# A YOCO step (RWKV-7 layer, then latent attention) with the rotary halves produced by extra projection columns instead of moved by DMA, and the decode rows of the output product accumulated in one PSUM row group

**Profiler page.** The page is one execution under the profiler, slowest core; times in us unless marked ns, Lnnn a source line. Parts: engine busy times, 40 slices in busy tenths (PEclk is TensorE's granted clock), DMA queues, the critical chain, the costliest instruction groups (busy, mean ns, idle before and its releaser), DMA issues.

```text
span 1198.9 us, 25675 instructions
## 1 busy us (share of the span) xinstructions
PE 1074.1 (90%) x11515; PEld 790.0 (66%) x11515; DVE 513.7 (43%) x919; ACT 304.5 (25%) x569; POOL 105.7 (9%) x138
## 2 busy tenths in 40 slices
PE   2688999999999999999787797999999699999993
PEld 0467878778686877778463283788674567675573
DVE  0594355453545555453645926111202354443104
ACT  2113222222323212322301113222222244443011
POOL 0002001110101001110102411000010001000010
PEclk9799999999999999999997898899999799999887
DMA  8501022120303022130405238111223222423001
GB/s 340 208 1 71 2 75 72 39 108 3 145 2 141 6 74 73 30 117 3 195 20 215 112 140 330 40 65 73 94 78 81 72 89 98 167 104 128 0 1 72
DMA packets 18398, 110.48 MB, mean 92 GB/s; under 512 B 7016, under 2 KB 9840, under 8 KB 12272
## 3 DMA queue, kind: packets, MB, share of 16 engines
q1 hardware_dynamic: 11024, 84.59, 18.8%
q0 software_dynamic: 2304, 20.97, 4.8%
q10 hardware_dynamic: 4960, 3.27, 0.9%
HBM read 102.30 MB, written 5.19 MB: 90 GB/s over the span
## 4 chain that ended last, share of the span: by engine, by line
PE 75%; DVE 12%; issue 3%; ACT 2%; DMA 0%; ACTq 0%; DVEq 0%
PE pj L950 18%; PE bk L1054 10%; PE pj L1372 7%; PE pj L1302 5%; PE pj L1421 3%; PE pj L1298 3%; PE bk L1473 2%; PE bk L1401 2%; PE bk L883 2%; PE bk L1457 1%; PE bk L1458 1%; PE bk L1015 1%; PE bk L1120 1%; PE pj L1486 1%; PE bk L1091 1%
## 5 line engine op out<-in xcount | busy, mean ns | idle before, releaser
L950 PE MATMUL pj<-XM,ring 128*128 128x260 f32 x1024 | 253.8, 393 | 0.9 <-DVE XM L1714 0.9
L950 PEld LDWEIGHTS pj<-XM,ring 128*128 128x128 f32 x1024 | 185.7, 190 | 40.3 <-issue 12.1
L1054 PE MATMUL bk<-arena,ring 64*64 64x64 f32 x2560 | 92.6, 222 | 6.3 <-DVE arena L1790 5.5
L1054 PEld LDWEIGHTS bk<-arena,ring 64*64 64x64 f32 x2560 | 81.7, 136 | 24.8 <-issue 15.8
L1372 PE MATMUL pj<-XM,ring 128*128 128x260 f32 x352 | 79.2, 388 | 0.0
L1372 PEld LDWEIGHTS pj<-XM,ring 128*128 128x128 f32 x352 | 67.9, 193 | 10.6
L1796 DVE TENSOR_TENSOR arena<-arena,bk 128x512 f32<-128x512 f32 x40 | 27.5, 688 | 108.0 <-PE bk L1054 108.0
L883 PE MATMUL bk<-ring,cT 128*9 128x512 f32 x240 | 36.8, 716 | 21.0 <-DMA ring<-in_ada 21.0
L1928 DVE TENSOR_SCALAR arena<-bk 128x512 f32<-128x512 f32 x4 | 2.8, 692 | 94.0 <-PE bk L1325 65.0
L1771 DVE TENSOR_TENSOR ring<-bk,arena 128x512 f32<-128x512 f32 x32 | 22.1, 689 | 37.2 <-PE bk L1015 36.5
L825 ACT ACTIVATE arena<-bk,arena 128x128 f32<-128x128 f32 (+3 forms) x32 | 16.9, 528 | 82.6 <-DVE arena L2016 61.3
(11 more groups left out here) (338 smaller groups left out, 1801.8 us busy)
## 6 DMA issues: line engine op xcount, KB each, us to landing
ring<-in_ada SPq DMA_DIRECT2D x16, 2048.0 KB, 8.3
ring<-in_w_in SPq DMA_DIRECT2D x8, 2048.0 KB, 7.3
ring<-in_b_w_in SPq DMA_DIRECT2D x3, 2048.0 KB, 14.4
R<-in_xT SPq DMA_DIRECT2D x2, 2080.0 KB, 14.1
ring<-in_w_out SPq DMA_DIRECT2D x2, 2048.0 KB, 8.2
out_y<-R SPq DMA_DIRECT2D x4, 520.0 KB, 2.7
XM<-in_Sd SPq DMA_DIRECT2D x1, 2048.0 KB, 17.4
out_wkv_s<-XM SPq DMA_DIRECT2D x1, 2048.0 KB, 7.3
```

What stands on the lines that cost most here:

```text
L950: last = mm(pj[:, s, a, 0:HALF], w[:, e, k, :], XM[:, e, k, a * HALF:(a + 1) * HALF], start=(k == 0), stop=(k == KT - 1))
L1054: last = mm(bk[r, out, b * C:(b + 1) * C], lhsT[r, b, :], rhs_[r, b, :], start=True, stop=True)
```

**Starting point.**

| what | value |
|---|---|
| time, median of 3 runs | 1200.17 us (1198.49 to 1200.74) |
| the profiled execution | 1200.74 us, span in the trace 1198.9 us |
| TensorE (PE) busy | 1074.1 us, 90% of the span |
| VectorE (DVE) busy | 513.7 us, 43% |
| ScalarE (ACT) busy | 304.5 us, 25% |
| share of TensorE in the chain that ended last | 75% |
| mean granted TensorE clock | 0.952 of full speed |

**Computes.**

```python
def rope(x, pos):
    half = x.shape[-1] // 2
    ...
    x1, x2 = x[..., :half], x[..., half:]
    return jnp.concatenate([x1 * cos - x2 * sin, x1 * sin + x2 * cos], axis=-1)

def shared_kv(x, c, pos, ...):
    ...
    kv = h @ kv_w_a                                   # 1024 -> 256 + 64
    return rmsnorm(kv[..., :KV_LORA], kv_a_norm), rope(kv[..., None, KV_LORA:], pos)[:, :, 0]

def mla_mix(h, pos, c_kv, k_pe, k_pos, kv_w_b, w_in, q_norm, w_q, w_out):
    qg = h @ w_in
    q_a, gate = qg[..., :Q_LORA], qg[..., Q_LORA:]
    q = jnp.einsum('btr,rhe->bthe', rmsnorm(q_a, q_norm), w_q)   # 384 -> 8 x (128 + 64)
    q_nope, q_pe = q[..., :QK_NOPE], rope(q[..., QK_NOPE:], pos)
    ...
    return (o * jax.nn.silu(gate)) @ w_out
# both layers end with a product of the 1024-wide rows with a 1024 x 1024 w_out
```

**Change tried.** Three things change. The rotary weights of the queries get a second copy with the 32-column halves of each head swapped (`w_q` has now a second slot, with 4 plain and 4 swapped tiles, in place of `w_qr`), so the queries take 16 groups of six matmuls instead of 12; VectorE reads both products from PSUM and writes the rotated queries, and the eight DMAs are gone. The key projection likewise has 384 columns instead of 320, the last 64 with swapped halves. The four small DMAs to `qz` are issued ahead of the stores of keys and values instead of behind them. The decode rows of the output product (both layers) go to one group of 8 PSUM rows in one sum over k, and are turned back by four transposes of 8 rows.

```diff
@@ -243,7 +243,7 @@
         wr, dot = cutD(HD), cutD(1)
         bst, bag, rsd = cutD(6), cutD(2), cutD(1)
         ydt = cutD(P)
-        orow = shared[:, 1680:1680 + 512]
+        orow = shared[0:NS, 1680:1680 + 512]
         laterow = shared[:, 2192:2192 + 512]
 
         R1g = R1[:, :, :].rearrange("p a b -> p (a b)")
@@ -370,7 +370,6 @@
         s_bd = sem("layer1_projection_by_dve")
         s_qn = sem("q_latent_normed")
         s_uv = sem("uv_loaded")
-        s_qsw = sem("rope_halves_swapped")
         s_pidx = sem("page_rows_ready")
         s_pt = sem("page_table_loaded")
         s_ck = [sem(f"cache_loaded{i}") for i in range(3)]
@@ -408,17 +407,20 @@
 
         LATE = ADA_FIRST + ADA_PAIRS
         stream = [("ada", LATE), ("w_out", 0), ("w_out", 1), ("ada", LATE + 1), ("ada", LATE + 2), ("ada", LATE + 3),
-                  ("b_w_in", 0), ("b_w_in", 1), ("b_w_in", 2), ("kv_w_a", 0), ("w_q", 0), ("w_qr", 0), ("uk", 0)]
+                  ("b_w_in", 0), ("b_w_in", 1), ("b_w_in", 2), ("kv_w_a", 0), ("w_q", 0), ("w_q", 1), ("uk", 0)]
         SI = {key: n for n, key in enumerate(stream)}
         NADA = ADA_GROUPS - LATE
 
         SPL = 4
         NQ_O, NQ_R, NQ_A = 0, KT + 1, 2 * KT + 1
         NQ_O1 = NQ_A + QT
-        B_Q, B_PE, B_K, B_V, B_L = 11, 19, 23, 31, 39
+        B_Q, B_PE, B_K, B_V, B_L = 11, 19, 27, 35, 43
 
         def late_rows(i):
             return pj[:, 1, 0, :] if i == 0 else bk[:, 0, :]
+
+        def rope_slot(u):
+            return pjs[u % 2] if (u - 8) // 2 % 2 == 0 else bk[:, 2 * (u % 2):2 * (u % 2) + 2, 0:HALF]
 
         NSTEP = TT * H
 
@@ -428,7 +430,7 @@
             if name == "ada":
                 return s_wu, g - LATE + 1
             return {"w_out": (s_om, KT) if g else (s_ow, 1), "kv_w_a": (s_kvm, 5), "b_w_in": (s_bm, QT + 4 * g),
-                    "w_q": (s_bm, B_PE), "w_qr": (s_bm, B_K), "uk": (s_bm, B_L + 1)}[name]
+                    "w_q": (s_bm, B_K if g else B_PE), "uk": (s_bm, B_L + 1)}[name]
 
         block = ctx.enter_context(nc.Block())
 
@@ -511,11 +513,6 @@
                     sp.wait_ge(s_dd, 4)
                     sp.dma_start(o["wkv_s"], Sd).then_inc(s_dso, 16)
 
-            sp.wait_ge(s_ba, B_K)
-            for b in range(4):
-                dst, src = slice(b * 32, b * 32 + 32), slice((b ^ 1) * 32, (b ^ 1) * 32 + 32)
-                sp.dma_start(qa[dst], QP[src, 0:QT, :]).then_inc(s_qsw, 16)
-                sp.dma_start(rtmp[dst], QP[src, QT, :]).then_inc(s_qsw, 16)
             for i in range(2):
                 sp.wait_ge(s_dv, NS - 2 + i)
                 sp.dma_start(WO[i], d["b_w_out"][i]).then_inc(s_bw[i], 16)
@@ -715,7 +712,7 @@
 
             def out_rows(layer):
                 act.wait_ge(s_ow, layer + 1)
-                mark(A(orow, bk[:, 3, :], ACT.Identity), s_owa)
+                mark(A(orow, bk[0:NS, 3, :], ACT.Identity), s_owa)
 
             def out_rows_turned(layer):
                 act.wait_ge(s_odt, layer + 1)
@@ -798,9 +795,11 @@
             for t in range(H):
                 act.wait_ge(s_bm, B_Q + t + 1)
                 mark(A(two(QN[:, t, :]), pjs[(B_Q + t) % 2], ACT.Identity), s_ba)
-            for i in range(4):
-                act.wait_ge(s_bm, B_PE + i + 1)
-                mark(A(two(QP[:, i, :]), pjs[(B_PE + i) % 2], ACT.Identity), s_ba)
+            act.wait_ge(s_bd, KT + 4)
+            act.wait_ge(s_zq, 1)
+            for hp in range(2):
+                for e in range(2):
+                    act.dma_start(qz[e * ROPE:(e + 1) * ROPE, e, hp:H:2, :], QP[hp * ROPE:(hp + 1) * ROPE, :, T:N]).then_inc(s_qpd, 16)
 
             base = B_K
             for t in range(H):
@@ -810,11 +809,6 @@
                 act.wait_ge(s_bm, base + H + t + 1)
                 mark(A(VN[:, t // 2, (t % 2) * 512:(t % 2) * 512 + 512], bk[:, t % 2, :], ACT.Identity), s_ba)
             act.wait_ge(s_bm, base + H + 2 * TT + 1)
-            act.wait_ge(s_bd, KT + 4)
-            act.wait_ge(s_zq, 1)
-            for hp in range(2):
-                for e in range(2):
-                    act.dma_start(qz[e * ROPE:(e + 1) * ROPE, e, hp:H:2, :], QP[hp * ROPE:(hp + 1) * ROPE, :, T:N]).then_inc(s_qpd, 16)
             mark(A(qlat, bk[:, 2, 0:2 * H * NS].rearrange("p (a h s) -> p a h s", a=2, h=H), ACT.Identity), s_ba)
 
             def row_exp(n):
@@ -1307,14 +1301,13 @@
 
                 w = out_weights(layer, 0)
                 for k in range(KT):
-                    j = k % 4
-                    last = mm(bk[j * G32:j * G32 + NS, 3, :], src[:, k, T:N], w[:, k, :], start=(k < 4), stop=(k >= 4))
+                    last = mm(bk[0:NS, 3, :], src[:, k, T:N], w[:, k, :], start=(k == 0), stop=(k == KT - 1))
                 last.then_inc(s_ow, 1)
 
             def turn_out_rows(layer):
                 pe.wait_ge(s_owa, layer + 1)
                 for t in range(SPL):
-                    last = mm(bk[:, 3, t * NS:(t + 1) * NS], orow[:, t * P:(t + 1) * P], sel[:, 0:NS], start=True, stop=True)
+                    last = tr(bk[:, 3, t * NS:(t + 1) * NS], orow[:, t * P:(t + 1) * P], ident[0:NS, 0:NS])
                 last.then_inc(s_odt, 1)
 
             def finish_sums(layer):
@@ -1381,7 +1374,7 @@
 
             n = SI[("kv_w_a", 0)]
             arrived(n)
-            kw = ring[:, n % 3, 0:KT * 320].rearrange("p (k e) -> p k e", k=KT)
+            kw = ring[:, n % 3, 0:KT * 384].rearrange("p (k e) -> p k e", k=KT)
             pe.wait_ge(s_hh, 3)
 
             def kv_turn(t):
@@ -1398,7 +1391,7 @@
                 if t >= 2:
                     pe.wait_ge(s_kvn, t - 1)
                 for k in range(KT):
-                    last = mm(bk[0:c, t % 2, 0:320], HK[:, k, t * P:t * P + c], kw[:, k, :],
+                    last = mm(bk[0:c, t % 2, 0:384], HK[:, k, t * P:t * P + c], kw[:, k, :],
                               start=(k == 0), stop=(k == KT - 1))
                 last.then_inc(s_kvm, 1)
                 if t >= 1:
@@ -1407,36 +1400,45 @@
 
 
             pe.wait_ge(s_qn, 1)
-            for u in range(12):
-                n = SI[("w_q", 0) if u < 8 else ("w_qr", 0)]
-                if u in (0, 8):
-                    arrived(n)
-                w = ring[:, n % 3, 0:QT * (D if u < 8 else H * ROPE)].rearrange("p (k e) -> p k e", k=QT)
+            for u in range(16):
+                n = SI[("w_q", u // 8)]
+                arrived(n)
+                w = ring[:, n % 3, 0:QT * D].rearrange("p (k e) -> p k e", k=QT)
+
+                out = pjs[(B_Q + u) % 2] if u < 8 else rope_slot(u)
                 if u < 2:
                     pe.wait_ge(s_bd, KT - 1 + u)
+                elif u < 8:
+                    pe.wait_ge(s_ba, B_Q + u - 1)
+                elif u < 12:
+                    pe.wait_ge(s_ba, B_PE)
+                    pe.wait_ge(s_kvn, 5)
+                    pe.wait_ge(s_kvs, 5)
                 else:
-                    pe.wait_ge(s_ba, B_Q + u - 1)
+                    pe.wait_ge(s_bd, KT + (u - 8) // 2 - 1)
+                e = u if u < 8 else (u - 8) // 2 + 4 * (u % 2)
                 for k in range(QT):
                     for a in range(2):
-                        last = mm(pjs[(B_Q + u) % 2][:, a, :], w[:, k, u % 8 * P:(u % 8 + 1) * P],
-                                  qa[:, k, a * HALF:(a + 1) * HALF], start=(k == 0), stop=(k == QT - 1))
+                        last = mm(out[:, a, :], w[:, k, e * P:(e + 1) * P], qa[:, k, a * HALF:(a + 1) * HALF],
+                                  start=(k == 0), stop=(k == QT - 1))
                 last.then_inc(s_bm, 1)
 
             n = SI[("uk", 0)]
             arrived(n)
             uk = ring[:, n % 3, 0:2048].rearrange("p (a e) -> p a e", a=2)
             ukT = ring[:, n % 3, 2048:4096].rearrange("p (h c) -> p h c", h=H)
+            pe.wait_ge(s_bd, KT + 3)
             for h in range(H):
-                pe.wait_ge(s_ba, B_K + max(h - 1, 0))
+                if h >= 2:
+                    pe.wait_ge(s_ba, B_PE + h - 1)
                 for a in range(2):
                     last = mm(pj[:, h % 2, 0, :], uk[:, a, h * P:(h + 1) * P], ckvT[:, a, 0:T], start=(a == 0), stop=(a == 1))
                 last.then_inc(s_bm, 1)
             pe.wait_ge(s_uv, 16)
-            pe.wait_ge(s_kvn, 5)
-            pe.wait_ge(s_kvs, 5)
+            pe.wait_ge(s_bd, KT + 4)
             for t in range(2 * TT):
                 if t >= 2:
-                    pe.wait_ge(s_ba, B_V + t - 1)
+                    pe.wait_ge(s_ba, B_PE + H + t - 1)
                 for a in range(2):
                     last = mm(bk[:, t % 2, :], ckvT[:, a, (t // 2) * P:(t // 2 + 1) * P],
                               UV[:, a, (t % 2) * 512:(t % 2) * 512 + 512], start=(a == 0), stop=(a == 1))
@@ -1548,7 +1550,7 @@
                         last = mm(bk[:, 1 + a, s * H:(s + 1) * H], o4[:, s, c], wsel[:, s, :], start=False, stop=(s == NS - 1))
                 last.then_inc(s_col, 1)
 
-            pe.wait_ge(s_ba, B_L + 1)
+            pe.wait_ge(s_ba, B_L + 1 - 8)
```

(23 more changed lines are left out.)

**Effect.** Run time went up by 1.6%.

The changed kernel takes 1218.66 us (median; 1217.05 to 1219.83), against 1200.23 us for the kernel before in the same measurement: a ratio of 1.0155, interval 1.0138 to 1.0173, or 18.4 us more. That is slower, as forecast, but 0.66 us above the top of the range and 6 us above the forecast time.

The account below looks back on a forecast made before the run. The prediction took TensorE to set the pace wherever the change acts: 24.5 us added and 12 us removed, net 12.5 us more, gave 1212.5 us, range 1206 to 1218, with a chance of 0.91 for slower.

Parts of the forecast that it names:

- 3 us of higher clock: Start of the attention: about 7 us ran at half speed; without the idle some 3 us come back.
- the 3.6 us that the prediction assumed: Layer 1 decode rows: half clock for 3.6 us, then 5.2 us follow, 8.8 in all, 5.2 more than before.

**Why the direction was right and the size too small.**

The change made the kernel slower because it gives TensorE, which sets the pace at each of the places touched, about 26 us more work and takes 9 us of idle away from it. In the traces that is 10.5 us in the query rotation, 4.2 us in the key projection and 11.2 us in the decode rows of the output products (5.1 and 6.1 us). Runs with one part put back, or kept alone, confirmed it: with the decode rows put back into four groups they took 10.2 us less (7.8 us in the measured time), with the key projection put back to 320 columns it took 26.4 instead of 30.6 us, and a kernel with only the query part took 12.4 us more from its first query product to its first key product than the same kernel without it.

Two steps of the prediction failed, both around the four small DMAs: it put at nothing what these hold up where they are now issued (4.4 us), and it counted on 3 us of higher clock, once the idle that they cause is gone, that did not come.

- Predicted: four more query groups cost 10.5 us, since TensorE is the limit and the swap DMAs that they replace were hidden. Right. The stage grew by 10.5 us in the changed kernel. With the query part alone, only 0.6 us of its added time came back before the attention.
- Predicted: 64 more columns make each key tile a fifth longer, 4.3 us in all. Right: 4.31 to 5.16 us a tile, 4.2 us over the stage, and 4.2 us when it was undone. The normalisation behind the tiles hid nothing of it.
- Predicted: the decode rows cost 5.2 us more in each layer, because products that go to four partition groups of PSUM run beside each other and products that go to one don't. Right in mechanism: 1.81 to 6.92 us in layer 0, a factor of 3.8, and 1.90 against 7.03 us in two kernels that ran the rows of layer 1 at full clock, a factor of 3.7. The Trainium skill (TensorEngine Tiling (Array Packing), section "Performance Considerations") says the same: a stationary operand of up to 32 columns allows four column tiles at once. The traces agree with that. In layer 1 the change cost 6.1 us, since the clock stayed at 0.50 for the first 5.3 us of the rows and not for the 3.6 us that the prediction assumed.
- Predicted: 9 us of idle ahead of the attention go, by the earlier small DMAs. Right: 9.5 us became 0.4 us. With nothing but these DMAs moved, in the kernel before, to SyncE's queue, the time fell by 0.87% (0.48 to 1.25%), some 10 us.
- Predicted: issuing the four small DMAs some 30 us earlier only removes the wait. The sum has no term for what they hold up at their new place. Wrong, and this is the largest miss: the key products of the heads took 18.2 us instead of 13.8 us, 4.4 us more. ScalarE issues the four DMAs for 2.93 us, having first waited for the last rotation, and stores the key products after that. TensorE filled both PSUM slots, stood 2.5 us, and then ran at a mean granted clock of 0.68 for 5 us, which makes most of the other 1.9 us. With the DMAs issued by SyncE the wait was gone and the keys took 13.7 us. The Trainium skill (DMA: Bandwidth & Descriptors, section "Issuing engines are not separate DMA queues") says that starting DMAs on several engines at once saves only the time that a sequencer takes to start them, which is usually small beside the DMA. The trace agrees for a single one of these DMAs, 0.73 us of issuing against a median of 4.6 us from issue to landing; but four in a row held ScalarE for 2.93 us, in front of a store that TensorE waited for.
- Predicted: without the idle, 3 us of low clock at the start of the attention come back. Wrong: nothing came back, the first scores ran at 0.50 as before. The idle was taken for the cause because it stood in front of the low clock in the trace. With the idle removed from the kernel before, the clock was at 0.50 at the same point. With the sixteen eight-column products of the latent queries moved ahead of the values, the attention began at 1.00 and the dip stood in the values. So at this place the clock falls behind those short products, during which TensorE counts as busy, and the idle came on top. The short products alone don't settle it everywhere: 32 records with eight moving columns also stand directly ahead of the decode rows of layer 1, and in two of the eight traces the clock stayed at 1.00 behind them. What decides between the two outcomes is open.

The sum forecast 12.5 us more. With 4.4 us for the keys, 3 us of clock that didn't come back, 0.4 us less from the idle (the latent queries took 4.3 instead of 3.7 us) and 0.9 us for the decode rows of layer 1 it is 21.2 us, against 21.3 us between the traces and 18.4 us between the medians. The last 3 us between these two are not settled. The same decode rows of layer 1 took 7.03, 8.73 and 9.65 us in kernels that don't differ there, so the low stretches of the clock shift from trace to trace, and each trace is one execution. With one part undone the measured time moved by 2 to 4 us more or less than that part's own time in the trace, which is no more than the 4 to 6 us by which such a comparison is uncertain, by the intervals of the two ratios.

**What to carry to other kernels.**

On a kernel bound by TensorE, moving data movement into extra matmul columns costs every column; ask first whether the DMAs were waited for. Here they were hidden, and the only exposed wait came from four other DMAs that stood late in ScalarE's program: issued by SyncE as soon as their data was there, they gave some 10 us (0.87%, with 0.48 to 1.25% as the interval) without any other change. When an issue is moved forward in an engine's program, look at what stands behind it (here the stores that free PSUM) and put it on an engine that has nothing to store. Products with an eight-column stationary operand and a long moving one are worth spreading over the four partition groups: with the rows of both layers put back there they took 10.2 us less, and the turning took 0.9 us more.

**What the runs showed of the hardware.**

- The granted clock fell to 0.50 behind the sixteen matmuls with eight moving columns each that make the latent queries (32 records, 3.6 to 4.6 us) in all eight traces. In seven of them it fell before these products ended or within 0.5 us of their end, with TensorE counted as busy up to the end of the products. In the changed kernel with the key columns put back it was still at 1.00 for the first scores and fell in the wait of 1.45 us behind them. It took 4 to 8 us of the following stage to come back to 1.00.
- The same kind of products doesn't always bring the clock down. Behind the 32 records with eight moving columns ahead of the decode rows of layer 1 it fell in six traces and stayed at 1.00 in two (the changed kernel with the small DMAs on SyncE, and the kernel with the query part alone); no run here shows why.
- One matmul of an eight-column stationary operand and 512 moving columns costs as much as one of 128 columns: 16 records took 7.03 us at full clock and 32 records of the key products 13.97 us. In four partition groups 16 records took 1.90 us at a clock of 1.00 and 3.60 us at 0.50.
- Issuing a DMA of the decode queries (8 KB; the four made 1088 packets) held the sequencer for 0.73 us (2.93 us for four) on ScalarE and 0.67 us (2.66 us for four) on SyncE.
